# Modulation products and router logits in four 32-column tiles instead of two

## The edit

Slices of the contraction go round four column tiles instead of two, so that PSUM holds four partial sums, at partitions 0, 32, 64 and 96. ScalarE copies 98 partitions instead of 34 (112 instead of 48 for the logits). The transposes of the modulation rows become products with the constant selection matrix, which has a one where the partition modulo 32 is the column's number: they turn the rows and add the four partial sums. VectorE is left with one addition, that of the bias. In attention a chunk is two pieces of four slices instead of four pieces of two, so that the last turn there comes at an earlier pair.

```diff
--- before.py
+++ after.py
@@ -53,7 +53,7 @@
 BW = 512
 SLOTS = 6
 SLOT = 4096
-ADA_W, ADA_R = 32, 34
+ADA_W, ADA_R = 32, 98
 
 
 C_ID, C_ROPE, C_MASKF, C_MASKB, C_RESET = 0, 128, 128 + LT * 128, 256 + LT * 128, 384 + LT * 128
@@ -325,7 +325,7 @@
         ada_at |= {(2, 2 * i + 1): [x] for i, x in enumerate(ada_steps(0, (2, 3, 4, 5)))}
         ada_pieces, ada_rest = [], list(range(1, 16, 2)) + list(range(16, 48))
         for what, l, i in ada_steps(1, range(2)):
-            for piece in range(4 if what == "chunk" else 1):
+            for piece in range(2 if what == "chunk" else 1):
                 at = ada_rest.pop(0)
                 ada_pieces.append((at, what, l, i, piece))
             ada_at[(3, at)] = [(what, l, i)]
@@ -573,16 +573,16 @@
                         if g % 2 == 0 and g:
                             pe.wait_ge(ada_s.cols, g // 2)
                         for k in range(KD):
-                            half = (k % 2) * ADA_W
-                            last = mm(bank(7)[half:half + ADA_W, :], SC[:, k, :], slot(("ada", l, i))[:, k, :],
-                                      start=(k < 2), stop=(k >= KD - 2))
+                            strip = (k % 4) * ADA_W
+                            last = mm(bank(7)[strip:strip + ADA_W, :], SC[:, k, :], slot(("ada", l, i))[:, k, :],
+                                      start=(k < 4), stop=(k >= KD - 4))
                         last.then_inc(ada_s.product, 1)
                         pe.drain().then_inc(free(("ada", l, i)), 1)
                     else:
                         pe.wait_ge(ada_s.rows, 12 * l + 2 * i + 2)
                         for k in range(KD):
-                            last = nc.tensor.transpose(bank(7)[:, ADA_R * k:ADA_R * (k + 1)], ADA_ROWS[:, k::KD],
-                                                       ident[0:ADA_R, 0:ADA_R])
+                            last = mm(bank(7)[:, 2 * k:2 * k + 2], ADA_ROWS[:, k::KD], CONST[0:ADA_R, C_SEL:C_SEL + 2],
+                                      start=True, stop=True)
                         last.then_inc(ada_s.turned, 1)
 
             def norm_turn(l, w, tiles):
@@ -597,9 +597,9 @@
                     if t >= 2:
                         pe.wait_ge(r.part_out, r.n.part_out + t - 1)
                     for k in range(KD):
-                        half = (k % 2) * ADA_W
-                        last = mm(bank(5 + t % 2)[half:half + ADA_W, 0:P], RWP[:, k, :], UT[:, k, t * P:(t + 1) * P],
-                                  start=(k < 2), stop=(k >= KD - 2))
+                        strip = (k % 4) * ADA_W
+                        last = mm(bank(5 + t % 2)[strip:strip + ADA_W, 0:P], RWP[:, k, :], UT[:, k, t * P:(t + 1) * P],
+                                  start=(k < 4), stop=(k >= KD - 4))
                     last.then_inc(r.part, 1)
 
                 def regroup(t):
@@ -607,7 +607,7 @@
 
                     r = rt[l]
                     pe.wait_ge(r.part_out, r.n.part_out + t + 1)
-                    last = mm(bank(4)[:, t * E:(t + 1) * E], LROW[0:48, t % 2, :], CONST[0:48, C_SEL:C_SEL + E],
+                    last = mm(bank(4)[:, t * E:(t + 1) * E], LROW[0:112, t % 2, :], CONST[0:112, C_SEL:C_SEL + E],
                               start=True, stop=True)
                     if t == tiles - 1:
                         last.then_inc(r.logits, 1)
@@ -922,11 +922,11 @@
                         pe.wait_ge(ada_s.rows, g)
                         if g % 2 == 0:
                             pe.wait_ge(ada_s.cols, g // 2)
-                    for k in (2 * piece, 2 * piece + 1):
-                        half = (k % 2) * ADA_W
-                        last = mm(bank(7)[half:half + ADA_W, :], SC[:, k, :], slot(("ada", l, c))[:, k, :],
-                                  start=(k < 2), stop=(k >= KD - 2))
-                    if piece == 3:
+                    for k in range(4 * piece, 4 * piece + 4):
+                        strip = (k % 4) * ADA_W
+                        last = mm(bank(7)[strip:strip + ADA_W, :], SC[:, k, :], slot(("ada", l, c))[:, k, :],
+                                  start=(k < 4), stop=(k >= KD - 4))
+                    if piece == 1:
                         last.then_inc(ada_s.product, 1)
                         pe.drain().then_inc(free(("ada", l, c)), 1)
 
@@ -1131,10 +1131,9 @@
                 for what, l, i in ada_at.get(where, ()):
                     if what == "turn":
                         dve.wait_ge(ada_s.turned, 6 * l + i + 1)
-                        cols, turned = MCOL[:, l, i * KD:(i + 1) * KD, :], bank(7)[:, 0:KD * ADA_R].rearrange("p (k w) -> p k w", w=ADA_R)
-                        dve_after(v.tensor_tensor(cols, turned[:, :, 0:2],
-                                                  VCOL[:, l, i * KD:(i + 1) * KD].unsqueeze(2).to_broadcast([P, KD, 2]), ALU.add))
-                        v.tensor_tensor(cols, cols, turned[:, :, ADA_W:ADA_R], ALU.add).then_inc(ada_s.cols, 1)
+                        cols, turned = MCOL[:, l, i * KD:(i + 1) * KD, :], bank(7)[:, 0:2 * KD].rearrange("p (k w) -> p k w", w=2)
+                        v.tensor_tensor(cols, turned, VCOL[:, l, i * KD:(i + 1) * KD].unsqueeze(2).to_broadcast([P, KD, 2]),
+                                        ALU.add).then_inc(ada_s.cols, 1)
                         if i in (1, 4):
                             dve.wait_ge(ada_s.cols, 6 * l + i + 1)
                             at = 48 + KD * (i // 3)
@@ -1674,7 +1673,7 @@
 
                 r = rt[l]
                 act.wait_ge(r.part, r.n.part + t + 1)
-                a(LROW[0:48, t % 2, :], bank(5 + t % 2)[0:48, 0:P], ACT.Copy).then_inc(r.part_out, 1)
+                a(LROW[0:112, t % 2, :], bank(5 + t % 2)[0:112, 0:P], ACT.Copy).then_inc(r.part_out, 1)
 
             def experts(l):
                 s, n = moe[l], NSLOT[l]
```

## What the kernel has to compute

```python
    for layer in range(DEPTH):
        m = jnp.split((s_lat @ ada_w[layer] + ada_b[layer])[:, None, :], 6, axis=-1)
        mc = jnp.split((s_ctx @ ada_w[layer] + ada_b[layer])[:, None, :], 6, axis=-1)
        u = rms_norm(h, norm1_g[layer]) * (1 + m[1]) + m[0]
        uc = rms_norm(hc, norm1_g[layer]) * (1 + mc[1]) + mc[0]
...
        h = h + m[2] * y
        u = rms_norm(h, norm2_g[layer]) * (1 + m[4]) + m[3]
        h = h + m[5] * expert_choice_ffn(u, moe_router[layer], moe_w_gate[layer], moe_w_up[layer], moe_w_down[layer])
...
    aff = jax.nn.softmax((hh @ w_router).astype(jnp.float32), axis=-1)   # in expert_choice_ffn
    gate, idx = lax.top_k(aff.transpose(0, 2, 1), cap)
```

## The kernel as it stood

| | |
|---|---|
| time, median of three | 2259.46 us |
| time of the profiled execution | 2260.59 us |
| its span | 2258.7 us |
| TensorE busy (matmuls) | 1970.1 us, 87% |
| VectorE busy | 1045.7 us, 46% |
| ScalarE busy | 871.0 us, 39% |
| modulation products, L577: 320 instructions | 79.0 us |
| fp32 products of the input projection, L836: 480 instructions | 191.2 us |
| DMA, mean rate over the span | 233 GB/s |

### Its profile

How to read it: one execution, slowest core, us unless ns; L and a number is a source line. 1 busy time by engine, 2 the same in 40 slices (tenths; PEclk the granted TensorE clock), 3 DMA queues, 4 the chain that set the end, 5 groups by cost and what they waited for, 6 DMA issues and landing times. The chain is left out here.

```text
span 2258.7 us, 24519 instructions
## 1 busy us (share of the span) xinstructions
PE 1970.1 (87%) x8712; PEld 1065.2 (47%) x8712; DVE 1045.7 (46%) x1690; ACT 871.0 (39%) x1433; POOL 228.8 (10%) x240
## 2 busy tenths in 40 slices
PE   3999989889869999999999699997895977877776
PEld 1444466564446676766766354434443322222222
DVE  1542246671368999999998202208615111001101
ACT  2221236561247888888886304412312100000000
POOL 2000010000000322213221000001000011001100
PEclk9999999999979999999999999998997999999998
DMA  9333301303358999999996711100118899999997
GB/s 314 83 112 112 134 35 38 113 10 140 129 220 321 357 389 370 374 378 373 384 369 230 257 37 38 37 0 1 74 38 340 349 402 410 412 403 402 411 411 293
DMA packets 79505, 525.15 MB, mean 233 GB/s; under 512 B 7026, under 2 KB 8081, under 8 KB 54865
## 3 DMA queue, kind: packets, MB, share of 16 engines
q1 hardware_dynamic: 66976, 486.55, 55.0%
q0 software_dynamic: 10960, 36.86, 5.9%
q10 hardware_dynamic: 1504, 0.87, 0.1%
HBM read 503.29 MB, written 20.99 MB: 232 GB/s over the span
## 5 line engine op out<-in xcount | busy, mean ns | idle before, releaser
L1279 DVE TENSOR_TENSOR WSPLIT<-RING,WSPLIT 128x1024 fp32r<-128x1024 f32 x384 | 448.8, 1218 | 40.1 <-ACT WSPLIT L1712 38.7
L1712 ACT ACTIVATE WSPLIT<-RING 128x1024 fp32r<-128x1024 f32 x384 | 399.2, 1061 | 100.3 <-PE PS L699 91.2
L699 PE MATMUL PS<-WSPLIT,XSPLIT 128*96 128x512 f32 x1536 | 370.9, 399 | 7.6 <-issue 4.4
L749 PE MATMUL PS<-RING,XR 128*64 128x512 f32 x1024 | 254.4, 650 | 77.2 <-DMA RING<-in_moe_w_gate 38.0
L699 PEld LDWEIGHTS PS<-WSPLIT,XSPLIT 128*96 128x96 f32 x1536 | 248.5, 164 | 117.3 <-DVE WSPLIT L1279 9.7
L836 PE MATMUL PS<-RING,UT 128*128 128x512 f32 (+1 forms) x480 | 191.2, 552 | 3.7 <-issue 1.9
L749 PEld LDWEIGHTS PS<-RING,XR 128*64 128x64 f32 x1024 | 74.9, 148 | 245.6 <-issue 133.2
L699 PE MATMUL PS<-WSPLIT,HSPLIT 128*96 128x512 f32 x768 | 185.7, 398 | 4.3 <-DVE WSPLIT L1279 4.3
L1332 DVE TENSOR_TENSOR XR<-XR,PS 128x512 f32<-128x512 f32 x16 | 11.0, 687 | 318.3 <-PE PS L749 318.3
L699 PEld LDWEIGHTS PS<-WSPLIT,HSPLIT 128*96 128x96 f32 x768 | 124.1, 163 | 63.1 <-DVE WSPLIT L1279 7.0
L1014 PE MATMUL PS<-RING,UT 128*128 128x512 f32 x320 | 140.2, 596 | 1.2 <-issue 0.8
(11 more groups left out here) (245 smaller groups left out, 2193.8 us busy)
## 6 DMA issues: line engine op xcount, KB each, us to landing
RING<-in_moe_w_gate SPq DMA_DIRECT2D x64, 2048.0 KB, 12.9
RING<-in_moe_w_up SPq DMA_DIRECT2D x64, 2048.0 KB, 13.5
RING<-in_moe_w_down SPq DMA_DIRECT2D x64, 2048.0 KB, 10.6
RING<-in_ada_w SPq DMA_DIRECT2D x24, 2048.0 KB, 13.6
RING<-in_gla_w_in SPq DMA_DIRECT2D x6, 2048.0 KB, 8.2
RING<-in_attn_w_in SPq DMA_DIRECT2D x4, 2048.0 KB, 8.3
xhat<-XR POOLq DMA_DIRECT2D x10, 512.0 KB, 16.6
RING<-in_gla_w_out SPq DMA_DIRECT2D x2, 2048.0 KB, 10.4
```

The costliest lines, as they stand in the source:

```text
L699: last = mm(bank(out + nn)[0:NPAD, :], X[:, x_part, kk, :], w[:, w_part, nn * BW:(nn + 1) * BW], start=(kk == 0 and x_part + w_part == 0), ...
L749: last = mm(o.rearrange("p (x k) -> p x k", k=4), X, w.rearrange("p (x k) -> p x k", k=KD)[:, :, 4 * nn:4 * nn + 4], start=(kk == 0), stop ...
L1279: v.tensor_tensor(w[:, 1], RING[:, sl, k * D:(k + 1) * D], w[:, 0].bitcast(F32), ALU.subtract).then_inc(slot_free[sl] if k == 3 else s.low, 1)
L1712: a(WSPLIT[:, buffer_of(e, i), 0], RING[:, sl, k * D:(k + 1) * D], ACT.Copy).then_inc(s.high, 1)
```

## A guess before measuring

TensorE was taken to set the pace in the projection and first part of attention, weight stream or splitting in the expert stages. Projection 10.4 + attention 4 + start 2.5 + logits 2.5 = 19 us saved: 2240 us, range 2230 to 2257.

## Measured

About level: a run takes 0.32% more time than it did.

The changed kernel takes 2268.77 us against 2261.99 us in the runs beside it: a ratio of 1.0032, 95% interval 1.0023 to 1.0042. It is slower by 0.3%, where 0.9% faster was forecast. Its profiled execution has a span of 2265.1 us.

The account below looks back on a forecast made before the run.

Parts of the forecast that it names:

- The chunk in four tiles: Projection: instructions start about 0.11 us apart, a chunk takes near 2.0 us; eight chunks save 1.7 us each, 13.6.
- The turn: Turning the modulation rows: 16 instructions instead of 8 in 1.07 us, 0.8 us more each, 3.2 for the projection's four.
- How many turns count: Four turns priced in the projection, two in attention, 7 x 0.8 us in all; readback and later route chunks bring nothing.
- The start: Before the projection only the last two chunks count, one at half clock in 6.16 us: 2.5 us net gained.
- Attention: Halving 16 pieces of 1.05 us saves about 7, less 1.6 for two turns; some 4 us get through.
- The logits: Routing: 16 instructions in 1.07 us, on PE's path in ten tiles; issue may limit, so half the ideal, 2.5 us.
- The strongest way to the other side: Four tiles stream no faster than two; only the dearer turns remain, 7 x 0.8 us: 2265 us; no separate chance given.

## Looking back

### Why the prediction was wrong

**The outcome and its cause.** The kernel became 0.3% slower (2268.77 against 2261.99 us) because the product that turns the modulation rows costs more than the four tiles save. Four tiles with the old turn (which leaves out two of the four partial sums) took 2232.99 us, the new turn with the old two tiles 2296.29, the kernel before beside both 2260.59: -27.6 and +35.7 us, which add up to the time of the whole change. The turn is dear because its stationary operand takes every eighth fp32 column, 32 bytes apart: with the same columns side by side, and nothing else changed but the copy that puts them there, a load took 192 instead of 335 ns, a turn 1.71 instead of 3.72 us, and the kernel 2245.10 us, 0.7% faster than before.

By stage, from the first instructions of each in one profiled execution of each kernel (us; "both" is the changed kernel):

| stage | before | both | tiles, old turn | turn alone | columns side by side |
|---|---|---|---|---|---|
| up to the projection | 69.3 | 67.0 | 63.1 | 73.2 | 66.0 |
| projection | 237.3 | 241.6 | 223.9 | 257.0 | 229.7 |
| attention | 207.3 | 211.2 | 202.1 | 214.8 | 205.6 |
| from the output projection on | 1744.8 | 1745.3 | 1740.2 | 1754.3 | 1742.4 |

**The chunk in four tiles: right.** From starts 0.21 us apart in two tiles against 0.44 at full width the prediction put a chunk near 2.0 us instead of 3.63; it took 1.92. The eight chunks of the projection were to save 13.6 us, and with the old turn the projection is 13.4 us shorter (237.3 to 223.9).

**The turn: the step that failed.** It was priced at 0.8 us more than the old one, by the product that adds up the partial logits, whose instructions were read as starting 0.1 to 0.19 us apart with 185 ns loads. The turn took 2.72 us more (3.72 against 1.00), 0.233 us an instruction, above all of that range; and 16 instructions at 0.1 to 0.19 make 0.6 to 2.0 us more, of which the 0.8 was the low end. Both products have 128 fp32 columns as stationary and few moving, so the likeness seemed good; but the logits' stationary lies side by side and the turn's is strided. With side-by-side columns the turn is 0.71 us dearer than the old one (1.71 against 1.00), near the forecast. The old turn was no warning: it read the same strided rows as transposes, 8 instructions and not 16, at 0.125 us each with loads of 202 ns. The number of partitions has no part in it: 34 of them load in 332 ns, 98 in 335. The Trainium skill, SBUF — State Buffer, Specifications (TRN2), states that SBUF has 16-byte cachelines, that full bandwidth wants at least two hits in each, and that each crossing to a new one pays; by that rule columns 32 bytes apart never hit one twice. The fall from 335 to 192 ns agrees, but the 202 ns of the transposes, which read the same strided rows, do not, so the rule alone does not explain the turn; what makes the two differ is open. The page TensorE: Matmul & The Clock Gate of the Trainium skill, section LDWEIGHTS (loading the stationary operand), puts a load at the columns over 1.2 in ns, whatever the contraction; by it 128 columns are an estimated 107 ns. The equal loads of 34 and 98 partitions agree with the second part. The side-by-side turn has its instructions 107 ns apart, as the estimate, though the record of one load reads 192 ns; the strided one, with instructions 233 ns apart, lies far above it.

**The clock behind the turn: not in the sum.** Before, the granted clock in the projection was 1.00, behind the old turns too. In the changed kernel TensorE spends 3.7 us on loads and products of two columns, and after each of the four turns the next unit has a mean granted clock below 1 (0.83, 0.81, 0.81 and 0.59); behind the first it is 0.50, the 1.2 GHz level, for the first 2.16 us. The four units take 8.58, 8.81, 8.81 and 6.24 us instead of 7.13, 7.13, 7.13 and 3.72, or 7.3 us together. With the 4 x 2.72 = 10.9 us of the turns themselves this is 18.2 us against 13.6 saved, where the stage got 4.3 us longer. With 128 moving columns in the same long turn the kernel took 2262.19 us, 6.6 less, and the mean granted clock of ten executions was 0.948 instead of 0.944; two of the four falls were gone in the profiled one, where another stood at the start of the stage. With the short turn of side-by-side columns two of the four were gone also, in one execution. That few moving columns cost clock is supported by the time of ten executions; that the length of the turn takes part rests on one trace, and what decides in each single case stays open.

**How many turns count.** The prediction counted seven and put the rest, behind attention, at nothing. The new turn alone, in the kernel before, costs 35.7 us, and the table shows it in every stage: 3.9 at the start, 19.7 in the projection, 7.5 in attention and 9.5 behind it (40.6 in all, as the profiled execution of that kernel lay 5.0 us above its median). So in the changed kernel what lies behind attention became 0.5 us longer, although the logits gained 3.5 there.

**The start: met by luck.** Up to the projection 2.5 us net were to be gained, and 2.3 were. With the old turn it is 6.2 (69.3 to 63.1), and the dear turn took most of that back.

**Attention.** Four us were to be gained and 3.9 were lost. A modulation chunk is made there in pieces of about 1.0 us, sixteen before and eight after, one between two pairs of heads and tokens; half of sixteen at 1.05 us is 8.4, where the prediction put about 7. They count in full only while the 16 wide pairs run, where TensorE's products are busy for 74.3 of 84.3 us. These 84.3 us became 89.1: one piece fewer and one turn of 3.9 us more make 2.9, and behind that turn the first products took 2.08 and 1.06 us instead of 1.13 and 0.60. The rest, where pairs are narrow and TensorE waits for VectorE, held nine pieces and two turns before, and two pieces and one turn after. That is 9 x 1.0 + 2 x 1.0 against 2 x 1.0 + 3.7, 5.3 us of TensorE less, yet the stretch only went from 123.0 to 122.2 us: the waits of one line alone, the transposes of the probabilities, grew from 9.7 to 12.1 us. With the old turn, attention gains 5.2 us.

**The logits: right in kind, too small.** They were to gain 2.5 us, half the ideal, and gained 3.5. A tile's logits went from 1.00 to 0.57 us, and the stretch from the first transpose to the top-k's turn shrank by 2.4 us in the first layer (18.9 to 16.5) and by 1.1 in the second (13.5 to 12.4).

**The strongest way to the other side.** It was given as four tiles that stream no faster than two, at 2265 us. The time came near that, by another cause: the tiles were faster, and a turn cost 2.72 us more instead of 0.8, with a slower clock behind it.

### What to carry to other kernels

When work is split over more column tiles, price the product that puts the parts together by an instruction of the same kind, dtype and operand layout; a transpose of the same data is no such instruction. In an fp32 product a stationary operand of columns 32 bytes apart cost more than twice the time an instruction here (0.233 against 0.107 us), and having the producer write the columns side by side was far cheaper than reading them apart (a copy of 1.04 us instead of 0.60 on ScalarE, busy for 39% of the kernel before; the whole kernel took 2245.10 us instead of 2268.77). Where short products with few moving columns stand ahead of long ones, look for a slower clock behind them also: here it fell behind each of the four in the projection, 7.3 us together.

### What the runs showed of the hardware

- Four 128x32 column tiles: 16 instructions of 512 fp32 columns in 1.92 us, against 3.63 in two tiles (1.9 times as fast), and 16 of 128 columns 0.57 us ahead of the next work, against 1.00 (1.75 times), where issue had been expected to take half of the gain.
- A stationary operand with columns 32 bytes apart slows fp32 products (0.233 us an instruction, loads of 335 ns, against 0.107 and 192 side by side), but transposes of such rows ran at 0.125 us with loads of 202 ns; why the two differ was not tried.
- Moving 128 columns instead of 2 lengthened the strided turn of 3.72 us by only 0.1 to 0.15 us.
